# Linear attention's output gate ahead of its chunks, the dilated attention's first projections among them

## The diff under test

The gate's 16 projections are now made by feature block and group of 512 tokens (eight matmuls with 512 columns each), two in each unit ahead of the chunks; their result, times the norm's gain, is kept for the whole sequence in a tile `sil` of f32, which lies where the first values Vn lay, so that Vn is loaded later. The chunks lose the gate's work. The eight projections of the dilated attention's first pair go into the chunks as 16 halves, placed by FIRST_AT, with tiles of their own for queries (written by ScalarE) and keys (by VectorE). Banks are given out anew (the decays have one instead of two, the queries and keys three instead of four), and the general waits at the start of the dilated attention become one for each bank or tile.

```diff
+FIRST_AT = [3, 4, 4, 5, 6, 6, 7, 8, 8, 9, 10, 10, 11, 12, 13, 14]
...
-    ogg = nc.alloc_sbuf_tensor_at("ogg", [128, 2, 512], F32, offset=gla_base + 8192)
...
+    sil = nc.alloc_sbuf_tensor_at("sil", [128, 4, 4, 512], F32, offset=h_base)
+    k0T16 = nc.alloc_sbuf_tensor_at("k0T16", [128, SEQ], BF16, offset=h_base + 32768)
...
             def decay(u):
                 tg, pr = u // 2, u % 2
                 nc.tensor.wait_ge(a_glr, l * 4 + tg + 1)
-                if u >= 2:
-                    nc.tensor.wait_ge(a_e1, l * 8 + u - 1)
-                nc.tensor.matmul(bank(u % 2), lhsT=wa2[0:16, pr * 128:(pr + 1) * 128], rhs=glrT[0:16, tg * 512:(tg + 1) * 512],
+                if u >= 1:
+                    nc.tensor.wait_ge(a_e1, l * 8 + u)
+                nc.tensor.matmul(bank(0), lhsT=wa2[0:16, pr * 128:(pr + 1) * 128], rhs=glrT[0:16, tg * 512:(tg + 1) * 512],
                                  start=True, stop=True).then_inc(p_gx, 1)
+
 
             def queries(u):
                 tg, pr = u // 2, u % 2
                 if u >= 2:
-                    nc.tensor.wait_ge(v_qg, 2 * (l * 8 + u - 1))
-                mm_acc(bank(2 + u % 2), [wbB[:, dc, pr * 128:(pr + 1) * 128] for dc in range(8)],
+                    nc.tensor.wait_ge(v_kd, l * 8 + u - 1)
+                mm_acc(bank(2 + 2 * u % 3), [wbB[:, dc, pr * 128:(pr + 1) * 128] for dc in range(8)],
                        [xnT[:, dc, tg * 512:(tg + 1) * 512] for dc in range(8)]).then_inc(p_gq, 1)
 
             def keys(u):
                 tg, pr = u // 2, u % 2
-                if u >= 2:
-                    nc.tensor.wait_ge(v_kd, l * 8 + u - 1)
-                mm_acc(bank(4 + u % 2), [wbB[:, dc, 256 + pr * 128:384 + pr * 128] for dc in range(8)],
+                if u >= 1:
+                    nc.tensor.wait_ge(v_qg, 2 * (l * 8 + u))
+                mm_acc(bank(2 + (2 * u + 1) % 3), [wbB[:, dc, 256 + pr * 128:384 + pr * 128] for dc in range(8)],
                        [xnT[:, dc, tg * 512:(tg + 1) * 512] for dc in range(8)]).then_inc(p_gk, 1)
 
             def values(t):
                 if t > 0:
                     nc.tensor.wait_ge(v_gv, l * 16 + t)
-                else:
-                    nc.tensor.wait_ge(a_glr, l * 4 + 4)
-                mm_acc(bank(6), [xnT[:, dc, t * 128:(t + 1) * 128] for dc in range(8)],
+                mm_acc(bank(5), [xnT[:, dc, t * 128:(t + 1) * 128] for dc in range(8)],
                        [wbA[:, dc, :] for dc in range(8)]).then_inc(p_gv, 1)
 
             def keys_turned(u):
                 nc.tensor.wait_ge(v_kd, l * 8 + u + 1)
                 if u > 0:
                     nc.tensor.wait_ge(v_kdn, l * 8 + u)
-                pt = bank_bf(7)
+                pt = bank_bf(1)
                 for ch in range(4):
                     csl = slice((u // 2) * 512 + ch * 128, (u // 2) * 512 + (ch + 1) * 128)
                     ins = nc.tensor.transpose(out=pt[:, ch, :], in_=kd[:, u % 2, csl], identity=ident[:, :])
                 ins.then_inc(p_kdT, 1)
 
+            def gate(i):
+
+                tg, hd = i // 4, i % 4
+                if i >= 2:
+                    nc.tensor.wait_ge(v_gate, l * 16 + i - 1)
+                elif i == 0:
+                    nc.tensor.wait_ge(d_wV, 16 * (2 * l + 2))
+                    nc.tensor.wait_ge(a_glr, l * 4 + 4)
+                mm_acc(bank(6 + i % 2), [wbV[:, dc, hd * 128:(hd + 1) * 128] for dc in range(8)],
+                       [xnT[:, dc, tg * 512:(tg + 1) * 512] for dc in range(8)]).then_inc(p_gg, 1)
+
             nc.tensor.wait_ge(d_wa2, 16 * (l + 1))
             decay(0)
-            decay(1)
             nc.tensor.wait_ge(d_wB, val_b(l, "qk"))
             for u in range(8):
                 queries(u)
                 if u == 0:
+                    decay(1)
                     nc.tensor.wait_ge(d_wA, val_a(l, "gv"))
                 values(2 * u)
+                if u >= 2:
+                    gate(2 * u - 3)
                 keys(u)
                 if u + 2 < 8:
                     decay(u + 2)
                 values(2 * u + 1)
+                if u >= 1:
+                    gate(2 * u - 2)
                 if u > 0:
                     keys_turned(u - 1)
+            gate(13)
             keys_turned(7)
+            gate(14)
+            gate(15)
...
                 if n >= 2:
                     nc.tensor.wait_ge(v_att, k - 1)
+                elif n == 0:
+                    nc.tensor.wait_ge(a_e1, l * 8 + 8)
                 else:
-                    nc.tensor.wait_ge(a_e1, l * 8 + 8)
+                    nc.tensor.wait_ge(v_kdn, l * 8 + 8)
...
-            def gate(n):
-                k = l * 16 + n
-                if n >= 2:
-                    nc.tensor.wait_ge(v_gate, k - 1)
-                elif n == 0:
-                    nc.tensor.wait_ge(d_wV, 16 * (2 * l + 2))
-                    nc.tensor.wait_ge(v_gv, l * 16 + 16)
-                else:
-                    nc.tensor.wait_ge(v_kdn, l * 8 + 8)
-                for hd in range(4):
-                    ins = mm_acc(bank(6 + n % 2)[:, hd * 128:(hd + 1) * 128], [wbV[:, dc, hd * 128:(hd + 1) * 128] for dc in range(8)],
-                                 [xnT[:, dc, n * 128:(n + 1) * 128] for dc in range(8)])
-                ins.then_inc(p_gg, 1)
...
+            def first_pair(i):
+
+                j = i // 2
+                if i == 0:
+                    nc.tensor.wait_ge(d_wA, val_a(l, "dq"))
+                    nc.tensor.wait_ge(v_gate, (l + 1) * 16)
+                elif i == 2:
+                    nc.tensor.wait_ge(d_wB, val_b(l, "dk"))
+                if i % 2 == 0 and j >= 2:
+                    if j % 2 == 0:
+                        nc.tensor.wait_ge(a_q0, l * 4 + j // 2)
+                    else:
+                        nc.tensor.wait_ge(v_k0, 3 * (l * 4 + j // 2))
+                for dc in range(4 * (i % 2), 4 * (i % 2) + 4):
+                    ins = nc.tensor.matmul(bank(6 + j % 2), lhsT=wbs[j % 2][:, dc, 0:128], rhs=xnT[:, dc, (j // 2) * 512:(j // 2 + 1) * 512],
+                                           start=(dc == 0), stop=(dc == 7), skip_group_check=True)
+                if i % 2 == 1:
+                    ins.then_inc(p_dqk, 1)
+
             scores(0)
-            gate(0)
             for n in range(16):
                 if n + 1 < 16:
                     scores(n + 1)
                 outputs(n)
-                if n + 1 < 16:
-                    gate(n + 1)
+                for i in range(16):
+                    if FIRST_AT[i] == n:
+                        first_pair(i)
                 squares(n)
...
-            nc.tensor.wait_ge(v_gate, (l + 1) * 16)
-            nc.tensor.wait_ge(d_wA, val_a(l, "dq"))
-            nc.tensor.wait_ge(d_wB, val_b(l, "dk"))
-
...
                 if g >= 2:
                     nc.tensor.wait_ge(a_exp, g - 1)
-                if j == 0:
-                    nc.tensor.wait_ge(v_dq, (b + 1) * 4)
-                    nc.tensor.wait_ge(v_dk, (b + 1) * 12)
+                if pr == 0 and j == 0:
+                    nc.tensor.wait_ge(a_q0, (l + 1) * 4)
+                    nc.tensor.wait_ge(v_k0, (l + 1) * 12)
+                    nc.tensor.wait_ge(d_bias, 16 * (l + 1))
+
+                    nc.tensor.wait_ge(v_att, (l + 1) * 16)
+                elif pr == 0 and j == 1:
+                    nc.tensor.wait_ge(v_U, 30 * (l + 1))
+                    nc.tensor.wait_ge(v_orn, l * 16 + 15)
+                elif j == 0:
+                    nc.tensor.wait_ge(v_dq, (l * 3 + pr) * 4)
+                    nc.tensor.wait_ge(v_dk, (l * 3 + pr) * 12)
...
+                if pr == 0 and j == N16:
+
+                    nc.tensor.wait_ge(v_orn, (l + 1) * 16)
+                    nc.tensor.wait_ge(a_oln, (l + 1) * 16)
...
-            for j in range(8):
-                project(0, j, range(8))
-            nc.tensor.wait_ge(v_gmix, (l + 1) * 16)
-            nc.tensor.wait_ge(d_bias, 16 * (l + 1))
             for pr in range(4):
...
+            def gate(i):
+                k = l * 16 + i
+                tile = sil[:, i // 4, i % 4, :]
+                nc.scalar.wait_ge(p_gg, k + 1)
+                act_(out=tile, in_=bank(6 + i % 2), func=AF.Exp, scale=-1.0).then_inc(a_gex, 1)
+                nc.scalar.wait_ge(a_gex, k + 1)
+                act_(out=tile, in_=tile, func=AF.Ln, scale=1.0, bias=epsc[:, 1:2]).then_inc(a_gln, 1)
+                nc.scalar.wait_ge(a_gln, k + 1)
+                act_(out=tile, in_=tile, func=AF.Exp, scale=-1.0).then_inc(a_gsg, 1)
+
             softplus(0)
             for u in range(8):
                 if u + 1 < 8:
                     softplus(u + 1)
+                if u >= 2:
+                    gate(2 * u - 4)
                 decays(u)
+                if u >= 2:
+                    gate(2 * u - 3)
+            for i in range(12, 16):
+                gate(i)
...
-            def gate(n):
-                k = l * 16 + n
-                nc.scalar.wait_ge(p_gg, k + 1)
```

(135 more changed lines are left out.)

26 lines of the change are left out of this document (15 added, 11 removed).

## The computation

```python
xn = rmsnorm(h, pre_mix_g[i])
gq, gk, gv, gg, glr, dq, dk, dv = jnp.split(xn @ w_in[i], IN_SPLITS, axis=-1)
log_a = log_sigmoid(glr @ w_gla_a2[i] + b_gla_a[i]) / GLA_TAU
o_gla = gla_branch(gq, gk, gv, log_a)          # state carried over chunks
o_gla = rmsnorm(o_gla, gla_norm_g[i]).reshape(B, S, GLA_W)
o_gla = o_gla * jax.nn.silu(gg)                # the output gate
...                                            # dilated attention on dq, dk, dv
mix = jnp.concatenate([o_gla, o_dil], axis=-1) @ w_out[i]
h = h + rmsnorm(mix, post_mix_g[i])
...                                            # squared-ReLU MLP, per-layer gate
```

## Baseline

| what | before |
|---|---|
| time, median of 3 runs | 2125.3 us |
| the profiled execution: its time, span of its slowest core | 2127.04 us, 2126.0 us |
| spans of the eight cores | 2099.6 to 2126.0 us |
| TensorE, ScalarE, VectorE busy | 1961.5, 946.6, 852.0 us |
| 100-125 us (decays to values): PE, DVE, ACT busy of 25 us | 25.00, 16.72, 8.31 |
| 175-200 us (chunks): PE, DVE, ACT busy of 25 us | 18.24, 15.85, 19.98 |
| 225-250 us (first projections): PE, DVE, ACT busy of 25 us; granted clock | 21.63, 11.70, 3.37; 0.86 |
| 250-275 us (first logits): granted clock | 0.80 |
| start of the first chunk's scores, layer 1 and layer 2 | 139.47, 1188.91 us |
| one chunk's ScalarE operations of the gate (L840, L842, L844), mean | 0.597, 0.723, 0.630 us |

### One profiled run, no edit

How to read it: one execution, slowest core, us unless ns; L and a number is a source line. 1 busy time by engine, 2 the same in 40 slices (tenths; PEclk the granted TensorE clock), 3 DMA queues, 4 the chain that set the end, 5 groups by cost and what they waited for, 6 DMA issues and landing times.

```text
span 2126.0 us, 45741 instructions; the slowest of 8 cores (2099.6 to 2126.0 us)
## 1 busy us (share of the span) xinstructions
PE 1961.5 (92%) x18640; PEld 1235.8 (58%) x18640; DVE 852.0 (40%) x1110; ACT 946.6 (45%) x1518; POOL 122.4 (6%) x105
## 2 busy tenths in 40 slices
PE   4997899988999999899989869999989999999997
PEld 2455355543449954797444554555434699449953
DVE  3566333237341045202775653331553400550055
ACT  6448365558330034204753573565673200441164
POOL 2000000000000100100010000000000010001100
PEclk9999899889999999999999998996899999999999
DMA  9930011540458644964456200115415676469723
GB/s 211 190 53 2 1 46 56 80 159 11 69 70 81 72 72 78 116 65 63 127 125 149 41 2 1 46 56 80 159 23 75 72 72 72 78 80 108 75 70 119
DMA packets 261261, 166.19 MB, mean 78 GB/s; under 512 B 191008, under 2 KB 248512, under 8 KB 260800
## 3 DMA queue, kind: packets, MB, share of 16 engines
q0 software_dynamic: 189872, 93.97, 35.6%
q1 hardware_dynamic: 71184, 69.30, 10.2%
HBM read 234.15 MB, written 23.07 MB: 121 GB/s over the span
## 4 chain that ended last, share of the span: by engine, by line
PE 74%; ACT 8%; issue 8%; DVE 6%; DMA 3%; SPq 1%; ACTq 0%; DVEq 0%; POOLq 0%
PE pp L322 52%; PE pp L530 6%; PE pp L560 5%; PE pp L549 4%; PE pp L584 3%; DMA wbA<-w_mlp_out 2%; ACT junk L930 1%; DVE sgm L1303 1%; PE pp L630 1%; PE pp L591 1%; ACT ogg L842 1%; DVE orr L1180 1%; DVE tmp L1268 1%; ACT orr L851 1%; DVE mixT L1184 1%
## 5 line engine op out<-in xcount | busy, mean ns | idle before, releaser
L1283 DVE SCALAR_TENSOR_TENSOR hidT<-pp,sqr 128x512 bf16<-128x512 f32 x256 | 175.3, 690 | 436.9 <-ACT sqr L966 436.9
L966 ACT ACTIVATE sqr<-pp 128x512 f32<-128x512 f32 x256 | 152.6, 597 | 261.5 <-PE pp L322 233.5
L322 PE MATMUL pp<-wbA,hidT 128*128 128x128 bf16 x4096 | 234.2, 220 | 11.4 <-DMA wbA<-w_mlp_out 6.3
L322 PE MATMUL pp<-x2T,wbA 128*128 128x512 bf16 x1024 | 228.0, 383 | 16.0 <-DVE hidT L1283 15.2
L322 PEld LDWEIGHTS pp<-wbA,hidT 128*128 128x128 bf16 x4096 | 231.5, 98 | 13.0 <-issue 12.9
L322 PE MATMUL pp<-wbB,hidT 128*128 128x128 bf16 x4096 | 231.5, 219 | 1.4 <-issue 0.8
L322 PEld LDWEIGHTS pp<-wbB,hidT 128*128 128x128 bf16 x4096 | 229.3, 98 | 1.9 <-issue 1.8
L983 ACT COPY fbuf<-pp 128x512 f32<-128x512 f32 x64 | 37.5, 586 | 423.7 <-PE pp L322 423.7
L322 PE MATMUL pp<-x2T,wbB 128*128 128x512 bf16 x1024 | 223.6, 379 | 0.0
L892 ACT ACTIVATE ebf<-pp 128x1024 bf16<-128x1024 f32 (+1 forms) x120 | 121.2, 1010 | 144.9 <-PE pp L560 144.0
L322 PEld LDWEIGHTS pp<-x2T,wbA 128*128 128x128 bf16 x1024 | 100.7, 99 | 140.1 <-issue 22.8
(11 more groups left out here) (140 smaller groups left out, 2432.1 us busy)
## 6 DMA issues: line engine op xcount, KB each, us to landing
h<-x SPq DMA_DIRECT2D x32, 512.0 KB, 11.7
wbA<-w_mlp_in POOLq DMA_DIRECT2D x16, 1024.0 KB, 10.2
wbB<-w_mlp_in POOLq DMA_DIRECT2D x16, 1024.0 KB, 9.0
wbA<-w_mlp_out POOLq DMA_DIRECT2D x16, 1024.0 KB, 12.4
wbB<-w_mlp_out POOLq DMA_DIRECT2D x16, 1024.0 KB, 11.3
Vn<-v_natural SPq DMA_DIRECT2D x16, 768.0 KB, 5.8
h_between<-h SPq DMA_DIRECT2D x16, 512.0 KB, 2.7
h<-h_between SPq DMA_DIRECT2D x16, 512.0 KB, 11.7
```

The source lines that it names most:

```text
L322: ins = nc.tensor.matmul(ps, lhsT=lhs_list[i], rhs=rhs_list[i], start=(i == 0), stop=(i == n - 1))
L966: act_(out=sqr[:, q % 2, :], in_=bank(HB[q % 4]), func=AF.Square).then_inc(a_hsq, 1)
L1283: v.scalar_tensor_tensor(out=hidT[:, fb * 4 + q // 2, (q % 2) * 512:(q % 2 + 1) * 512], in0=bank(HB[q % 4]), scalar=0.0, in1=sqr[:, q % 2, ...
```

## A guess before measuring

It took a loop through three engines to bind the chunks before, ScalarE operations and row sum after. Terms of about -7 us a layer, twice -14, gave 2111 us; the clock's return made it 2104 us, range 2086 to 2117.

## Measured

Faster: a run takes 0.77% less time than it did.

The changed kernel takes 2110.18 us (median of 4 runs, 2107.62 to 2111.19), the kernel before 2126.07 us beside it: ratio 0.9923, 95% interval 0.9905 to 0.994, so about 16 us faster. In some executions the cores of one die ran at a lower granted clock and took longer; the times and ratios here leave them out. The spans of the eight cores are 2088.1 to 2108.8 us.

The account below looks back on a forecast made before the run.

Parts of the forecast that it names:

- -7 us a layer: Sum for each layer without the clock: -24 + 3 - 19.5 + 27.7 + 4 + 2 = about -7 us.
- clock term: Both layers: with the waits at both seams gone, half of roughly 7 us a layer comes back, 2111 to 2104 us.
- What bounds the chunks: Sixteen chunks: without the gate's operations a loop of about 3.4 us is left, taken as 3.6; 82 to 58 us.
- a loop through three engines: Chunks before the change: said to bind them, with row-sum matmuls 5.15 us apart though TensorE idles before each.
- The gates ahead of the chunks, +27.7 us: Ahead of the chunks, where TensorE never waits: sixteen gates at 1.73 us each add 27.7 us a layer.
- The +2 us for the last gates' banks: Ahead of the chunks: gates 14 and 15 wait for their banks, plus 2 us a layer.
- The projections behind the chunks, -19.5 us: After the chunks, 225.3 to 244.8 us: the first pair's projections vanish there, minus 19.5 us a layer.
- their cost inside, +3 us: In the chunks: half projections mostly fit TensorE's idle time; two in one chunk and the copies stretch it, plus 3 us.
- The seam at the first chunk, +4 us: Before the first causal mask: the last gate's three ScalarE operations and VectorE product stand ahead, plus 4 us a layer.
- the premise: Clock gain's condition: the waits at both seams, at the chunks' start and end, are gone.

## Review

### Why the prediction was right, and where it missed

The prediction was 2104 us, range 2086 to 2117; measured were 2110.2. The main cause of the result: from the third chunk on ScalarE's gate operations waited for VectorE's last product of an earlier chunk, a ring of 5.24 us between these two engines, in which TensorE had idle time that nothing used. Without the gate the pace is 3.4 us, but the gate's projections cost on TensorE, ahead of the chunks, what that saves: with the gate moved alone the kernel took 2128.4 us, ratio 1.000 (0.9988 to 1.0012) to the one before. Only the first pair's projections, laid into the idle time that the new loop still has, made it faster, by about 16 us: ratio 0.9923.

That the time came within 6 us of the forecast is in part luck. Without the clock the forecast's terms gave -7 us a layer; from the decays to the first logits it was -10.3 and -11.6 us, with what the clock did there (medians of the eight cores). From there to the output projection, where the forecast had only its clock term, a gain, the layers took 3.7 and 2.0 us longer. The two misses partly cancel.

- **What bounds the chunks.** Said: without the gate a loop through ScalarE's operations and the row sum, 3.4 us, taken as 3.6. Right. With the gate moved alone the row sums were 3.40 us apart and took 52.9 us from first to sixteenth instead of 78.5. In the kernel before, with 28 of the 32 gate matmuls of each chunk left out, the chunk stayed at 5.25 us, even while TensorE ran at half clock. The prediction had that chunk bound by a loop through three engines; the timeline shows ScalarE and VectorE alone in it.
- **The gates ahead of the chunks, +27.7 us.** Measured +27.6 in the medians of both layers. The +2 us for the last gates' banks were not a net cost: the waits are there, 1.5 us, but a wait of 1.8 us for the last turned keys went at the same place.
- **The projections behind the chunks, -19.5 us, and their cost inside, +3 us.** The stretch from the last row sum to the first logits fell from 19.9 to 2.5 us, by 2.1 us less than was said, as TensorE still waits 1.9 us for the last copy of the keys. Inside, the halves stretch the chunks by 4.6 and 1.5 us in the two layers (57.5 and 56.1 us against 52.9 and 54.6).
- **The seam at the first chunk, +4 us: over-sized.** The wait was foreseen in place and cause: the last gate's sigmoid and product stand ahead of the first mask, and TensorE idles 3.44 us. But two gate projections, some 1.95 us each, no longer stand ahead of the first row sum, so from the first scores to it the time only went from 5.6 to 6.5 us. That the wait would bring a half-clock stretch of its own was not foreseen.
- **The clock: the step that missed.** Said: with the waits at both seams gone, half of about 7 us a layer comes back, 7 us in all. Behind the chunks it did: the half-clock time around the first logits fell from 13.7 to 6.8 us in both layers; half of such a time is lost, so 3.4 us a layer came back, as forecast. But the premise failed at the chunks' start, where a wait of 1.77 us gave way to one of 3.44, although the sum itself had priced a delay there: the half-clock time rose from 0 to 10.2 and 3.4 us, the granted clock from 175 to 200 us fell from 1.00 to 0.77, the row sum took 2.04 instead of 1.10 us, and the first chunks were 4.9 us apart instead of 3.4. And at the end of the dilated attention, of which the prediction said nothing, it rose from 37.5 and 41.0 to 54.6 and 51.2 us; why is not known. So the mean granted clock did not rise at all; the median cores of the two dies had 0.965 and 0.964 before and 0.960 and 0.961 after. The term was 7 us of gain in the prediction and none in the kernel. With the last two gates moved into chunks 0 and 1 the wait fell to 1.35 us, the clock stayed at 1.00 around the first chunks in five of eight cores (all eight in layer 2), and the kernel took 2097.0 us.
- **The waits for each bank** had no term of their own. Putting the general waits back made the first logits 1.9 us later in each layer and left the time where it was (2108.2 us).

Open: from the first logits to the output projection the medians are 201.5 and 202.2 us before and 205.2 and 204.2 after, and 205.1 and 205.3 with the gate moved alone. A half-clock stretch of varying length lies at the end of it in all kernels; what sets its length, and why it is longer once the gate is moved, was not tested. Three other kernels were not tried: the gate moved alone without the new wait at the first chunk, the old chunks with a third half for the gate's buffer, and the projections in the chunks with the gate left there, as its two banks are those that the projections use.

### What to carry to other kernels

Moving work from a loop that waits to a stretch where TensorE never waits need not be a gain by itself: price it at full rate where it lands (here 27.6 us a layer) against what the loop's faster pace gives back (here 25.6 and 24.1 us from first to sixteenth row sum in the two layers). In this kernel it paid when the freed banks and idle time were then filled with other TensorE work from a serial stretch. Find the ring that holds the loop before choosing what to move: here it ran through ScalarE and VectorE alone and was closed by one wait for a buffer. And look at the seam that the move makes: the tail of the moved work (here a sigmoid and a product) should not stand, in any engine's order, ahead of the operation that the next stage starts with.

### What the runs showed of the hardware

- A wait of a few us at a seam can cost more than itself. TensorE idled 3.44 us and then ran at 1.2 GHz, the lower of its two levels, with the same matmuls at 2.04 instead of 1.10 us; in layer 1 the window of 25 us had 0.66 to 0.86 in all eight cores. The Trainium skill, "TensorE: Matmul & The Clock Gate", section "What's actually happening", gives these two levels, 1.2 and 2.4 GHz, and the traces agree: the granted clock of every core is 1 or one half of full speed.
- The same wait does not always have the same effect. A half-clock stretch came with the wait of 3.44 us in 16 of 16 cases (eight cores, two layers), the wait of 3.7 us ahead of the last row sum of the kernel before in 13 of 16, the waits of 1.35 and 2.28 us with two gates moved into the chunks in 3 of 16, and the wait of 1.77 us ahead of the chunks of the kernel before in 3 of 16.
- Repeated shorter waits do it as well. In the kernel before with most gate matmuls left out, TensorE idled 1.0 to 3.3 us in every chunk (slowest core, 190 to 225 us), and its clock changed level again and again: row sums of 2.05, 1.10 and 2.05 us followed each other, 5.25 us apart. The granted clock there was 0.86 from 175 to 200 us, against 1.00 with the whole matmuls, and the chunks were none the slower, since TensorE did not set their pace.
- Nor does a busy TensorE always have the upper level. Windows of 60 us over the end of the dilated attention and the start of the output projection, core 6 before (395 to 455 us) and core 0 after (380 to 440 us), columns as above:

```profile
395.00:455.00 60.00, 55.34 (x415) 30.98 (x413) 9.14 (x9) 26.86 (x33) 0.00 (x0) 0.52 0.47 86
```

```profile
380.00:440.00 60.00, 55.32 (x424) 31.19 (x423) 9.14 (x9) 28.84 (x36) 0.00 (x0) 0.53 0.48 90
```

TensorE is busy for 55 of 60 us and has half the clock for nearly all of it, with the change and without. The busy share is itself raised by the half clock, at which each matmul lasts longer. In other cores of the same executions the same window has 0.54 to 0.72. With 38 to 55 us at half clock in each layer (medians) this is a larger loss than any at the two seams, and it was not looked into.
